# A two-layer conditioned decoder trunk on eight cores: modulation row sums on VectorE, and another order of products in the token mixing

**Trace summary.** One profiled execution on the slowest core, in us unless ns is written; L12 is line 12 of the kernel. 1 busy time (PEld: TensorE's weight loads), 2 busy tenths in 40 slices (PEclk: granted clock), 3 DMA queues, 4 the chain that ended last, 5 costly groups with the idle time before them and its releaser, 6 DMA issues.

```text
span 3240.3 us, 50614 instructions; the slowest of 8 cores (3224.1 to 3240.3 us)
## 1 busy us (share of the span) xinstructions
PE 3062.0 (94%) x18596; PEld 1477.1 (46%) x18596; DVE 1335.7 (41%) x2804; ACT 1145.4 (35%) x1687; POOL 239.3 (7%) x370
## 2 busy tenths in 40 slices
PE   3899999889989999999999999999798999999998
PEld 1344444434545444444444444454354544444443
DVE  2331315474475442222253232356636644332325
ACT  3301015237777541111150101353577764301013
POOL 1000001021000000000000000011110000000000
PEclk8999999999999999999999999999899999999999
DMA  9336265522211443433413412171322144422202
GB/s 211 62 58 100 46 98 132 136 41 39 54 21 47 111 78 59 82 69 65 85 34 66 85 26 52 66 176 33 56 44 41 40 94 70 65 46 39 40 7 104
DMA packets 55760, 225.33 MB, mean 70 GB/s; under 512 B 9696, under 2 KB 16160, under 8 KB 50080
## 3 DMA queue, kind: packets, MB, share of 16 engines
q0 software_dynamic: 37472, 152.80, 28.9%
q1 hardware_dynamic: 18048, 69.28, 6.5%
HBM read 341.27 MB, written 25.17 MB: 113 GB/s over the span
## 4 chain that ended last, share of the span: by engine, by line
PE 87%; DVE 5%; issue 3%; DMA 2%; ACT 2%; DVEq 0%; POOL 0%; ACTq 0%; POOLq 0%; SPq 0%
PE ps L271 77%; PE ps L527 4%; PE ps L544 2%; ACT arena L673 1%; PE ps L304 1%; DMA hs<-hT 1%; DMA arena<-ada_w 1%; PE ps L530 1%; DVE arena L897 1%; PE ps L290 1%; DVE hT L897 1%; DVE arena L907 1%; DVE imp L907 1%; ACT nT L673 0%; DVE hT L907 0%
## 5 line engine op out<-in xcount | busy, mean ns | idle before, releaser
L271 PE MATMUL ps<-nT,arena 128*128 128x512 bf16 x7424 | 1663.3, 383 | 31.2 <-ACT nT L673 25.2
L673 ACT ACTIVATE arena<-ps 128x512 f32<-128x512 f32 (+5 forms) x1096 | 777.1, 740 | 1719.0 <-PE ps L271 1568.1
L271 PEld LDWEIGHTS ps<-nT,arena 128*128 128x128 bf16 x7424 | 723.0, 99 | 906.2 <-issue 89.0
L271 PE MATMUL ps<-arena 128*128 128x512 bf16 (+1 forms) x3840 | 814.2, 369 | 3.6 <-DVE hT L907 2.8
L897 DVE TENSOR_TENSOR arena<-arena,ps 128x512 bf16<-128x512 f32 x352 | 242.0, 687 | 980.2 <-PE ps L271 945.8
L271 PEld LDWEIGHTS ps<-arena 128*128 128x128 bf16 (+1 forms) x3840 | 362.3, 98 | 417.3 <-issue 8.2
L907 DVE SCALAR_TENSOR_TENSOR hT<-ps,der,hT 128x512 f32<-128x512 f32 x448 | 335.8, 750 | 356.8 <-PE ps L271 356.3
L544 PEld LDWEIGHTS ps<-hT,arena 128*128 128x128 bf16 x3296 | 162.5, 98 | 110.6 <-issue 5.4
L527 PE MATMUL ps<-arena,hT 128*128 128x512 bf16 x560 | 176.6, 380 | 11.1 <-ACT arena L673 9.3
L544 PE MATMUL ps<-hT,arena 128*128 128x65 bf16 x3296 | 175.9, 194 | 1.5 <-ACT arena L673 1.5
L673 ACT ACTIVATE nT<-arena,modT,der 128x512 bf16<-128x512 f32 x192 | 145.7, 804 | 33.6 <-DVE arena L897 33.5
(11 more groups left out here) (98 smaller groups left out, 1262.5 us busy)
## 6 DMA issues: line engine op xcount, KB each, us to landing
arena<-ffn_w_in POOLq DMA_DIRECT2D x88, 512.0 KB, 5.7
arena<-mixw POOLq DMA_DIRECT2D x80, 512.0 KB, 5.8
arena<-ada_w POOLq DMA_DIRECT2D x72, 512.0 KB, 7.1
arena<-ffn_w_out POOLq DMA_DIRECT2D x8, 2048.0 KB, 16.1
hs<-hT SPq DMA_DIRECT2D x8, 2048.0 KB, 9.2
hT<-hs SPq DMA_DIRECT2D x8, 2048.0 KB, 10.2
hT<-x SPq DMA_DIRECT2D x4, 2048.0 KB, 22.2
arena<-c_rope SPq DMA_DIRECT2D x16, 512.0 KB, 6.0
```

The lines of the kernel that those rows point to most:

```text
L271: ins = e.matmul(out, lhsT=lhsT, rhs=rhs, start=(i == 0), stop=(i == len(pairs) - 1))
L673: e.activation(out=out, in_=in_, func=func, **kw).then_inc(*done("act_done", *names))
```

**Starting point.**

- median of 3 runs: 3249.38 us (3247.64 to 3394.19)
- the profiled execution: its own time: 3242.16 us
- its span, slowest core (core 2): 3240.3 us (all cores: 3224.1 to 3240.3 us)
- mean granted TensorE clock of that core: 0.980 of full speed
- TensorE busy: 3062.0 us, 94% of the span
- VectorE busy: 1335.7 us, 41%
- ScalarE busy: 1145.4 us, 35%
- GpSimd busy: 239.3 us, 7%
- chain that ended last: TensorE's share: 87%
- modulation matmuls on TensorE (line 290), busy: 38.9 us in 1152 matmuls
- loads of the modulation's weights: 72 of 512.0 KB, median 7.1 us to landing

**Reference program.**

```python
D_MODEL, SEQ, DEPTH, D_FF, GM_CHUNK = 1024, 2048, 2, 2816, 128

for l in range(DEPTH):
    mod = (jax.nn.silu(c) @ ada_w[l] + ada_b[l]).reshape(B, 3, 3, 1, D)

    n = _modulate(_rmsnorm(h, norm_g[l, 0]), mod[:, 0, 0], mod[:, 0, 1])   # xn * (1 + scale) + shift
    h = h + 0.5 * mod[:, 0, 2] * _swiglu(n, ffn_w_in[l, 0], ffn_w_out[l, 0])

    n = _modulate(_rmsnorm(h, norm_g[l, 1]), mod[:, 1, 0], mod[:, 1, 1])
    z = n @ mix_w_in[l]
    zq, zkv, zg, zuv, zga, zgb = jnp.split(z, IN_SPLITS, axis=-1)
    ...
    y_a = _nsa(...)                 # 8 heads of 64: compressed, selected and window attention, causal
    y_b = _gmlp(zuv, ...)           # u * (W_s v + b) in chunks of 128 positions, after gelu and layer norm
    merged = jax.nn.sigmoid(zga) * (y_a @ proj_a[l]) + jax.nn.sigmoid(zgb) * (y_b @ proj_b[l])
    h = h + mod[:, 1, 2] * (merged @ w_out[l])

    n = _modulate(_rmsnorm(h, norm_g[l, 2]), mod[:, 2, 0], mod[:, 2, 1])
    h = h + 0.5 * mod[:, 2, 2] * _swiglu(n, ffn_w_in[l, 1], ffn_w_out[l, 1])
return _rmsnorm(h, final_g)
```

**Patch.** The modulation's product: the first 8 loads of layer 0 stay on TensorE. The other 64 come in another layout (output channel on partitions, 1024 inputs along each row, two rows of channels in a load), and VectorE multiplies each half (128x1024) with silu(c), which a new DMA and one activation spread over all partitions, and sums along the row in the same instruction; the sums are written straight to the modulation tile. These halves stand between VectorE's other work of the feed-forward.

The gated branch: six gate products that used to be attention's fillers are made in it: one at each of the last four chunks, two behind the last. The first scores of the attention, with the exponentials that belong to them, stand behind the last chunk instead of ahead of the last two. The late queries stand at chunks 1 to 8 instead of 1 to 13, the gate weights load earlier. Two small tiles move into the arena, which frees room for the new one.

The attention has 74 fillers in place of 80, at other steps, and in the later rows the values of the compressed branch, the penalties and the transposes back stand at later steps.

```diff
+        scrow = sb("scrow", [128, D], BF16)
...
-        hcT = sb("hcT", [128, 2, 128], BF16)
...
-        crope = sb("crope", [64, 2, NCMP], F32)
...
-            def mod_step(l, s):
-                sub, k = s // 12, s % 12
-                if k == 0:
-                    bank(7, "mod", l, sub, "n")
-                if k == 8:
-                    bank(7, "mod", l, sub, "g")
-                sv = weights("ada", l, s).rearrange("p (k f) -> p k f", k=8)
+            def mod_step(s):
+                if s == 0:
+                    bank(7, "mod")
+                sv = weights("ada", 0, s).rearrange("p (k f) -> p k f", k=8)
                 on.wait_ge(*point("scb"))
                 for fc in range(2):
                     j = s * 2 + fc
                     for kc in range(8):
                         ins = e.matmul(PS(7, 0, 128, j, j + 1), lhsT=sv[:, kc, fc * 128:(fc + 1) * 128],
                                        rhs=scb[:, kc:kc + 1], start=(kc == 0), stop=(kc == 7))
-                names = [("used", "ada", l, s)]
-                if k == 7:
-                    names.append(("filled", "mod", l, sub, "n"))
-                if k == 11:
-                    names.append(("filled", "mod", l, sub, "g"))
-                ins.then_inc(*done("pe_done", *names))
+                ins.then_inc(*done("pe_done", ("used", "ada", 0, s), *([("filled", "mod")] if s == 7 else [])))
...
-                        for _ in range(chunk_steps(l, i, c)):
-                            mod_next()
...
-                        for _ in range(out_steps(l, i, tb)):
-                            mod_next()
...
-                    if tq == 14:
-                        on.wait_ge(*point("const"))
-                        on.wait_ge(*point("kin", l))
-                        on.wait_ge(*point("kin_rows", l))
-                        on.wait_ge(*point("moved", l, 2))
-                        on.wait_ge(*point("moved", l, 3))
-                        on.wait_ge(*point("vev", l, 15))
-                        on.wait_ge(*point("vones", l))
-                        cmp_scores(l, 0)
-                        cmp_scores(l, 1)
-                        scores(l, 0)
-                        scores(l, 1)
                     if tq + 2 < 16:
                         vproj(tq + 2)
                     if tq < 12:
                         uproj(tq % 4, tq // 4 + 1)
                     if tq in LATE_Q:
                         next(late_queries)
+                    if tq >= 12:
+                        gate(l, 0, *GATES[tq - 12], PROJ)
                     b = bank((6, 7), "sv", l, tq)
                     on.wait_ge(*point("vtok", l, tq))
                     for g in range(8):
                         ins = e.matmul(spatial_out(b, g), lhsT=vtok_buf(tq)[:, g * 64:(g + 1) * 64], rhs=wsT[:, g, :],
                                        start=True, stop=True)
                     ins.then_inc(*done("pe_done", ("filled", "sv", l, tq)))
+                on.wait_ge(*point("const"))
+                on.wait_ge(*point("kin", l))
+                on.wait_ge(*point("kin_rows", l))
+                on.wait_ge(*point("moved", l, 2))
+                on.wait_ge(*point("moved", l, 3))
+                on.wait_ge(*point("vev", l, 15))
+                on.wait_ge(*point("vones", l))
+                cmp_scores(l, 0)
+                cmp_scores(l, 1)
+                scores(l, 0)
+                scores(l, 1)
+                gate(l, 0, *GATES[4], 4)
+                gate(l, 0, *GATES[5], 5)
...
-            state["pe_mod"] = [(0, s) for s in range(36)]
-            for _ in range(8):
-                mod_next()
+            for s in range(8):
+                mod_step(s)
             stats((0, 0), 0)
             for l in range(2):
                 ffn(l, 0, 0, (l, 1))
-                while state["pe_mod"]:
-                    mod_next()
-                if l == 0:
-                    state["pe_mod"] = [(1, s) for s in range(36)]
...
-            return 0 if l and i else 2 if c < 6 and l == i == 0 else 1
-
-        def out_steps(l, i, tb):
-            return 0 if l and i or tb == 0 else 1
+            return 0 if l and i else 2 if c < 8 and l == i == 0 else 1
+
+        def out_steps(l, i, part, tb):
+            return 0 if l and i or tb == 0 or part == 2 else 1
...
-                    if tq == 14:
-                        act(gates, gates, AF.Tanh, ("gt", l), scale=0.5)
-                        cmp_exp(l, 0)
-                        cmp_exp(l, 1)
...
+                    else:
+                        if tq == 12:
+                            on.wait_ge(*point("moved", l, 10))
+                            on.wait_ge(*point("moved", l, 11))
+                        gate_tanh(l, *GATES[tq - 12])
+                act(gates, gates, AF.Tanh, ("gt", l), scale=0.5)
+                cmp_exp(l, 0)
+                cmp_exp(l, 1)
+
+            def gate_tanh(l, fc, tb, which):
+                on.wait_ge(*point("filled", "gab", l, fc, tb, which))
+                act(gate_buf(fc, tb, which), PS(bank_of("gab", l, fc, tb, which)), AF.Tanh,
+                    ("drained", "gab", l, fc, tb, which), scale=0.5)
...
+                    if i < 2:
+                        gate_tanh(l, *GATES[4 + i])
...
+            on.wait_ge(*point("crow"))
+            act(scrow[:], crow, AF.Silu, ("scrow",))
...
-                on.wait_ge(*point("filled", "mod", l, sub, part))
-                tt(modT[l][:, sub * 24 + c0:sub * 24 + c1], PS(7, 0, 128, sub * 24 + c0, sub * 24 + c1),
-                   ada_bT[:, l, sub * 24 + c0:sub * 24 + c1], ALU.add, ("drained", "mod", l, sub, part))
-                on.wait_ge(*point("drained", "mod", l, sub, part))
+                cols = slice(sub * 24 + c0, sub * 24 + c1)
+                if (l, sub, part) == (0, 0, "n"):
+                    on.wait_ge(*point("filled", "mod"))
+                    tt(modT[l][:, cols], PS(7, 0, 128, 0, 16), ada_bT[:, l, cols], ALU.add,
+                       ("mod", l, sub, part), ("drained", "mod"))
+                else:
+                    on.wait_ge(*point("used", "ada", l, sub * 12 + c1 // 2 - 1))
+                    tt(modT[l][:, cols], modT[l][:, cols], ada_bT[:, l, cols], ALU.add, ("mod", l, sub, part))
+                on.wait_ge(*point("mod", l, sub, part))
...
-            def mods(n):
+            def mod_halves(n):
 
                 for _ in range(n):
-                    if state["v_mod"]:
-                        l, s = state["v_mod"].pop(0)
-                        if s % 12 in (7, 11):
-                            mod_end(l, s // 12, "n" if s % 12 == 7 else "g")
+                    if not state["v_mod"]:
+                        return
+                    l, s, fc = state["v_mod"].pop(0)
+                    w = slot_of(("ada", l, s))[:, fc * D:(fc + 1) * D]
+                    on.wait_ge(*point("w", "ada", l, s))
+                    on.wait_ge(*point("scrow"))
+                    j = 2 * s + fc
+                    e.scalar_tensor_tensor(out=w, in0=w, scalar=1.0, in1=scrow[:], op0=ALU.mult, op1=ALU.mult,
+                                           accum_out=modT[l][:, j:j + 1]).then_inc(
+                        *done("vec_done", *([("used", "ada", l, s)] if fc else [])))
+                    if fc and s % 12 in (7, 11):
+                        mod_end(l, s // 12, "n" if s % 12 == 7 else "g")
...
+                halves = 0
...
-                        mods(chunk_steps(l, i, c))
+                        halves = 2 * chunk_steps(l, i, c)
...
+                    if halves:
+                        mod_halves(1)
+                        halves -= 1
...
-                        mods(out_steps(l, i, tb2))
+                        mod_halves(2 * out_steps(l, i, part, tb2))
...
-                    if tq in (13, 14):
-                        for fc in (2 * tq - 26, 2 * tq - 25):
-                            mix(("gab", l, 0, fc), l, fc)
+                    if tq == 9:
+                        mix(("gab", l, 0, 0), l, 0)
+                        mix(("gab", l, 0, 1), l, 1)
+                    if tq == 12:
+                        mix(("gab", l, 0, 2), l, 2)
+                        mix(("gab", l, 0, 3), l, 3)
...
+                if tb == 0:
+                    e.dma_start(out=crow, in_=crow_d.partition_broadcast(128)).then_inc(*landed("crow_in", ("crow",)))
...
+        crow = av(24 * KB, 4 * KB, F32)
+        crope = av(64 * KB, 8 * NCMP, F32).rearrange("p (a t) -> p a t", a=2)
+        hcT = av(65 * KB, 512, BF16).rearrange("p (g t) -> p g t", g=2)
...
-            places = {2: ((), (0,)), 4: ((0,), (0, 2)), 6: ((0, 5), (0, 2, 4)), 7: ((0, 5), (0, 2, 4, 6))}
+            places = {2: ((), (0,)), 4: ((0,), (0, 2)), 6: ((0, 5), (0, 3)), 7: ((0, 5), (0, 2, 4))}
             out = {ROW_AT[r] + k for r in range(16) for k in places[LEN[r]][r % 2]}
-            out |= {ROW_AT[16] + k for k in (0, 2, 7)}
-            out |= {ROW_AT[r] + 9 for r in (27, 29)}
```

(74 more changed lines are left out.)

**Predicted.** The prediction took TensorE to bound the feed-forwards (busy 473 of 478 us) and mostly the attention's steps. It summed 3249 - 24 + 2 - 16 - 3 = 3208 us, range 3190 to 3230.

**Outcome.** The edit saved 2.3% of the run time.

The kernel takes 3175.15 us in the median, against 3248.51 us before: ratio 0.9774, 95% interval 0.9755 to 0.9792, or 73 us less. The profiled execution took 3177.77 us; the spans of its cores are 3164.6 to 3176.1 us, 3168.8 us in the mean, where before they were 3234.9 us in the mean.

A forecast was written before the change was run, and what follows sets the result against it.

The forecast's parts named there:

- The term that failed: Attention's late rows: fillers wait 20.5 us for VectorE's merge in both layers; other steps recover a small part, 3 us net.
- The second term: Gated branch: six gate products move into TensorE's gap, 10 us of work; 8 us gained per layer, 16 in all.
- the modulation's sums: Feed-forwards: 64 blocks of 0.38 us leave TensorE, 24 us; VectorE's 128 sums, 1.4 us each, stay off the chain.
- 2 us at the start: Start of the kernel: one more transfer and one activation ahead of the first norm cost 2 us.
- The rival that sums set the pace: Feed-forwards: sums take 4 us instead of 1.4 beside 3.5 of TensorE, 154 us more, about 3360 us; slower given 3%.

**Why the prediction was wrong.**

The forecast was 3208 us, range 3190 to 3230, within 2%; the kernel takes 3175 us, 0.9774 of before. It named the three places of the change and the direction of each; the time fell out of the range since one term was far too small and another somewhat.

- **The term that failed: the late rows of the attention.** The forecast took 3 us in all for the new steps of fillers, compressed values, penalties and transposes: "other steps may recover a small part, and fewer fillers leave other waits open". Measured, the new order is worth 23 us. The changed kernel with the old order put back in rows 16 to 31 took 208.6 and 207.5 us for them in the two layers instead of 196.1 and 196.7 us; the kernel before with only the new order took 0.9931 of its time, with 10.6 and 12.7 us less in these rows. These 20 us above the term are the main cause why the kernel came out 33 us below the forecast.
- **Why it was worth so much.** The wait had been read and not followed. A filler is a product that stands between the attention's own; VectorE's merge takes its result out of PSUM (drains it). The profile before had 20.5 us of fillers waiting for that merge in two layers, and the change moved the very steps that cause it. All fillers share one PSUM bank. In the odd rows a filler at step 3 stood behind the compressed values, VectorE first worked through the chain that makes the selection from those values (4.0 us of short instructions) and drained the filler only then, and the filler of step 6 waited 0.6 to 1.8 us. With fillers at 0, 3 and 7 and the values at 4, the filler of step 3 is drained ahead of the chain, and the one of step 7 finds its bank free: the fillers' waits for VectorE in layer 0 fell from 11.9 to 3.2 us, and the waits of the scores for ScalarE from 4.6 to 2.3 us. The forecast took it for given that a moved filler only moves its wait.
- **Single moves were worth less than the whole, or nothing.** With the third filler of the odd rows one step later and nothing else, rows 16 to 31 took 7 us less in each layer. With only the values and the penalties later they took 0.6 and 1.2 us less, which is within the difference between chips, for the waits moved to the even rows. The changed kernel with only the fillers at their old steps took 209.9 and 209.8 us for these rows, and there 10.8 us of layer 0 were waits of a filler that shared step and bank with the transposes back. The penalties' wait was 5.9 us and is 6.7 us in layer 0, in rows of 9 steps instead of 8, so their later step shortened nothing there. How the 23 us divide between the moves wasn't measured beyond this.
- **The second term was too small by a third: the gated branch.** Six gate products, 10.4 us of work, went from the attention into a gap of TensorE there. The forecast took 8 us for each layer, 16 in all, since a part of the gap was to stay open. Gated branch and rows 0 to 15 fell by 8.3 and 7.4 us although they hold two gate products more, and rows 16 to 31 lost two of 1.73 us: 11.8 and 10.9 us, 23 in all. The kernel with the sums and the gated branch but the old late rows had a mean span of 3195.0 us, the one with the sums alone 3214.6 us: 20 us less. By the stages each layer gained slightly more than the moved work. TensorE's waits for other engines and transfers, from ScalarE's copy of the compressed values to row 15 of layer 0, fell from 22.8 to 13.6 us. Those that changed most were

```profile
PE ps L481 <- ACT arena L673: 6.5, 1, 6.5
...
PE ps L271 <- DVE arena L897: 2.8, 1, 2.8
PE ps L271 <- DVE hT L897: 2.3, 2, 2.0
```

  and with the change they are 0, 0.8 and 0.3 us; a wait for the gate weights' load is new:

```profile
PE ps L271 <- DMA arena<-mixw: 2.0, 2, 1.3
```

  The rest is the clock, which the forecast left out. It was granted at 0.72 in the mean from 710 to 740 us before, and is at 1.00 now. The same work, two products for the compressed scores, the scores and values of two steps and one gate product, ran without a wait at 0.50 of the clock before (back at 1.00 only for its end) and runs at 1.00 now (start us, us, what; before, then changed):

```profile
729.43 0.59 PE L271 MATMUL ps<-hT,kcT 128*15 128x512 bf16 x1 [2.00 <-DVE hT L897]
...
732.74 2.97 PE L271 MATMUL ps<-nT,arena 128*128 128x512 bf16 x8
735.54 0.59 PE L527 MATMUL ps<-hT 128*128 128x512 bf16 x2
```

```profile
725.47 0.38 PE L271 MATMUL ps<-hT,kcT 128*15 128x512 bf16 x1 [0.31 <-DVE hT L884]
...
729.04 0.59 PE L514 MATMUL ps<-hT 128*128 128x512 bf16 x2
```

  It took 735.54 - 729.43 = 6.1 us and takes 729.04 - 725.47 = 3.6 us, so the clock is about 2.5 us of the 11.8 us of layer 0, beside 9.2 us of waits. Which part of the waits went by the products in the gap, and which because the first scores no longer stand ahead of the last two chunks, no run separates.
- **Right: the modulation's sums.** The forecast was 64 blocks of 0.38 us off TensorE, 24 us, less 2 us at the start, with VectorE's sums off the chain. The kernel before with the sums alone took 0.9937 of its time (0.9914 to 0.996), 20 us less: 14.1 us between the layers, where 36 blocks are 13.7 us, and 6.5 us up to the end of the first feed-forward, where 26 blocks are 9.9 us. The start costs more than the 2 us: the first feed-forward begins 3.9 us later in that kernel and 2.8 us later in the changed one, where the last of the eight blocks that stayed on TensorE waits for its load until 41.2 us instead of 38.8 us (core 2). A sum takes 1.22 us and 0.08 us for reading the accumulator, against 1.4 us forecast. From 122 to 500 us of the changed kernel TensorE waits once, 5.1 us for ScalarE, and never for VectorE.
- **The rival that sums set the pace** didn't come near: 0.69 + 1.30 = 2.0 us of VectorE beside 3.5 us of TensorE.

The three parts, the feed-forwards with the sums, the gated branch and the order of the late rows, add up to 21.7 + 22.7 + 23.3 = 68 us; the mean span of the profiled executions fell by 66 us, as the projections of layer 1 and the last stage took 2.5 us more. The medians lie 73 us apart, the two profiled executions 3242.2 - 3177.8 = 64 us. The 5 to 7 us that are missing to the medians aren't explained by any stage.

**What to carry to other kernels.**

When the profile shows a wait at a shared buffer, follow it to what the releasing engine was doing in between: here it was another job, queued ahead, of 4 us. If a change moves either of the two, price the whole wait, not a small part of it, and check the order in every kind of row: with only the values later, the wait left the odd rows and came back in the even ones. Work moved into a gap of an engine that is otherwise full was worth its own time here, and the clock came back with it.

**What the runs showed of the hardware.**

- The multiply of two bf16 tensors of 128x1024 with a sum along the row takes 1218 ns and a separate accumulator read of 82 ns. A plain product of 512 float32 elements takes 684 ns here. By an estimate from these two, which takes their fixed part as equal, each further element costs (1218 - 684) / 512 = 1.04 ns, and the bf16 inputs brought no higher rate. The Trainium skill, "VectorE: DVE Perf Modes", section "The TRN2 errata", has (N + 151)/0.96 ns for the float32 tensor-tensor add, by which an estimate for 1024 elements is 1224 ns; the bf16 sum agrees with this rate.
- The 16 narrow matmuls of one column took 0.38 us on the chain of the kernel before, 24 ns each, though each brings a new 128x128 set of weights and is shown with a duration of 163 ns. The Trainium skill, "TensorE: Matmul & The Clock Gate", section "Back-to-back issue gap", puts such small ones at an issue floor of about 25 ns; the trace agrees.
- The granted clock: from 710 to 740 us of the kernel before, with TensorE busy for 16.1 us, it was 0.72 in the mean. It fell to 0.50, its lower level of 1.2 GHz, within a wait of 6.5 us that ended at 723.8 us, behind one of 2.8 us, and was back at 1.00 from about 735 us on, when TensorE had been busy since 729.4 us. In the changed kernel, where TensorE was busy for 24.1 us of the same stretch, it was 1.00 of 2.4 GHz throughout.
